# Two token mixers of a two-block network rebuilt as loops over weight pieces, with changes to expert sum, norms and gate

### What does this kernel compute?

```python
def diff_attention_mixer(h, mem, ...):            # 6 heads x 2 maps of 64, 256 keys
    q, k, v, qm = split(h @ w_in)                 # 2560 columns
    s = q @ k.T * scale + bias                    # bias: -slope * distance, chunks of 64 masked
    p = softmax(s)
    o = (p[:, :, 0] - lam * p[:, :, 1]) @ v
    o = rms_norm(o, subln_g) * (1.0 - lam_init)   # per head
    om = memory_attention(qm, mem, ...)           # 4 heads of 64, 256 memory rows
    return concatenate([o, om]) @ w_out

def hgrn2_mixer(h, mem, ...):                     # 6 heads of 128
    q, fz, i, g, qm = split(h @ w_in)             # 3328 columns
    f = lb + (1 - lb) * sigmoid(fz); k = (1 - lb) * sigmoid(-fz)
    o = hgrn2_chunkwise(q, k, i, log(f))          # decayed causal products, chunks of 64
    o = rms_norm(o, out_norm_g) * silu(g)
    om = memory_attention(qm, mem, ...)
    return concatenate([o, om]) @ w_out

def moe_swiglu(h, ...):                           # per expert e, top 2 of 8
    out = out + combine[:, e:e + 1] * ((silu(gt) * up) @ w_down[e])

h = h + sigmoid(rms_norm_2(h, ple_norm_g) @ w_ple_gate) * (p @ w_ple_proj)   # end of a layer
```

### What does the change do?

Both mixers become one loop each. In the first, three pieces are multiplied ahead, and the other seven are set between ten units (six heads of two maps, four memory heads). In the second, the memory heads run beside pieces 4 to 9, and level 0 to 5 of the recurrence beside pieces 7 to 12. `project_add`, `out_columns`, `head_norm`, `mixer_memory`, `attend` and `turn_*` go. The output weights are laid out by pairs of row blocks, so that a product has 512 columns and starts when two blocks of the result are there. The heads' norm is taken per pair of heads in the first mixer, and per tile of 128 tokens, straight from the banks, in the second.

```diff
-        projections(a_in, ["columns"] * 6 + ["rows"] * 3 + ["columns"], ...)
-        attend(HEADS, TRI, ..., maps=2, scalar_finish=True)
-        head_norm(O)
-        mixer_memory(KVA, qm, O, bufs)
-        out_columns(O, KT, GA, a_out)
-        project_add(a_out)
+            for n in range(3):
+                piece_tensor(n, 0, 1)
+            for s in range(N + 2):
+                if s < N:
+                    scores_tensor(s)
+                if 1 <= s <= N:
+                    turn_p_tensor(s - 1)
+                if s in HALVES:
+                    piece_tensor(*HALVES[s])
+                if s in (8, 9):
+                    last = out_tensor(0, 9 - s)
+                if s == 9:
+                    release_out(0, last)
+                if s == 10:
+                    out_tensor(1, 0)
+                if s >= 2:
+                    values_tensor(s - 2)
+                if s == 6:
+                    pair_turn_tensor(0)
+                if s == 9:
+                    pair_turn_tensor(1)
+            release_out(1, out_tensor(1, 1))
+            pair_turn_tensor(2)
+            out_tensor(2, 0)
+            pair_turn_tensor(3)
+            release_out(2, out_tensor(2, 1))
+            for t in range(TT):
+                last = out_tensor(3, t)
```

```diff
-        projections(b_in, ["columns"] * 6 + ["rows"] * 6 + ["columns"], ...)
-            for lv in range(-1, 7):
-                ...
-        mixer_memory(KVB[:, :, :], qm, O, ...)
-        out_columns(O, KT, GB, b_out)
-        project_add(b_out)
+        PIECES = [("f", c) for c in range(3)] + [("m", 0)] + [(kind, c) for kind in "qvg" for c in range(3)]
+            for n in range(13):
+                if 4 <= n < 8:
+                    memory_scores_tensor(n - 4)
+                if 5 <= n < 9:
+                    memory_turn_tensor(n - 5)
+                if n == 7:
+                    level_tensor(-1)
+                if n == 10:
+                    pe.wait_ge(finish_v.sem, finish_v.at(MEM_HEADS))
+                    turn_tile(0, 0)
+                    pair_done(turn_tile(0, 1))
+                piece_tensor(n)
+                if 6 <= n < 10:
+                    memory_values_tensor(n - 6)
+                if n >= 7:
+                    level_tensor(n - 7)
+            out_tensor(0, 0)
+            level_tensor(6)
+            across_tensor()
+            heads_tensor(0)
+            heads_tensor(1)
+            out_tensor(0, 1)
+            ...
+            for j in (1, 2, 3):
+                for t in range(TT):
+                    out_tensor(j, t)
```

```diff
+    def keep_busy(n, count, ops):
+        for _ in range(count):
+            pe.matmul(bank(n), ops[:, 0, 0:P], ops[:, 0:2, :], start=True, stop=True)
     def norm_columns(...):
         def tensor():
+            if meanwhile is not None:
+                meanwhile()
+            if busy:
+                keep_busy(*busy)
             banks_free()
             ...
                 last.then_inc(turned.sem, turned.one())
+            if busy and busy[2] is AH:
+                keep_busy(0, 9, AH)
-    norm_columns(GAINS[:, 4, :], dense_w)
+    norm_columns(GAINS[:, 4, :], dense_w, busy=(0, 16, HH))
-        norm_columns(GAINS[:, 2, :], b_in)
+        norm_columns(GAINS[:, 2, :], b_in, busy=(4, 18, AH))
-        norm_columns(g_moe, moe_w, parts=False, rows=True)
+        norm_columns(g_moe, moe_w, parts=False, rows=True, busy=(2, 16, AH))
-        norm_columns(g_pre, first, (columns_in,), full=True)
+        norm_columns(g_pre, first, (columns_in,), full=True, busy=None if layer else (4, 70, AH))
-        norm_columns(g_ffn, conv_w[layer])
+        norm_columns(g_ffn, conv_w[layer], busy=(0, 30, AH))
-                pe.matmul(bank(2 + h), PICKTS[k % 2][:, t, :], YA[:, h * 512:(h + 1) * 512], start=True,
-                          stop=True).then_inc(
+                pe.matmul(bank(2 + h), PICKRS[k % 2][:, t, :], YH[:, cut], start=True, stop=False)
+                pe.matmul(bank(2 + h), PICKRS[k % 2][:, t, :], YL[:, cut], start=False, stop=True).then_inc(
-        ple_tensor()
-        norm_columns(g_ple, ple_w[layer])
-        projections(ple_w[layer], ["rows"] * 4, ...)
+        norm_columns(g_ple, ple_w[layer], meanwhile=ple_tensor)
+        projections(ple_w[layer], ["rows"] * 4, ..., gate_embedding)
```

More of the change, by code:

```diff
@@ L340, in program @@
         rest_w[layer] += [W.plan([of_layer("w_in", layer, c, 9)]) for c in (8, 5, 6)]
-        out_w[layer] = W.plan([of_layer("w_o", layer, c, 4) for c in range(4)])
+        out_w[layer] = W.plan([of_layer("w_o", layer, c, 4) for c in (2, 3, 0, 1)])
         conv_w[layer] = W.plan([of_layer("conv_ff", layer, c, 3 * FTILES // 2) for c in range(3 * FTILES // 2)])
@@ L407, in program, with norm_columns @@
     DIAG = GC[:, 0, :].rearrange("p (t n) -> p t n", t=TT)
-    def norm_columns(gain, first, loaded=(), parts=True, full=False, rows=False):
+    def keep_busy(n, count, ops):
+        for _ in range(count):
+            pe.matmul(bank(n), ops[:, 0, 0:P], ops[:, 0:2, :], start=True, stop=True)
+    def norm_columns(gain, first, loaded=(), parts=True, full=False, rows=False, meanwhile=None, busy=None):
         begin()
@@ new lines, in differential_mixer, with segments, piece_tensor, scores_tensor @@
+        made = []
+        def segments(s):
+            return TRI if UNITS[s][0] == 2 else FULL
+        def piece_tensor(n, *halves):
+            if halves[0] == 0 and n >= 4:
+                pe.wait_ge(evac.sem, evac.at(n - 3))
+            project_tensor(a_in + n, n, "rows" if PIECES[n][0] == "v" else "columns", halves=halves)
+        def scores_tensor(s):
+            maps, h = UNITS[s]
+            pe.wait_ge(evac.sem, evac.at({2: (2, 2, 6, 6, 9, 9)[h], 1: 4}[maps]))
+            if s:
+                pe.wait_ge(exped.sem, exped.at(groups[s]))
+            for m in range(maps):
+                for q, w, c in segments(s):
+                    if maps == 2:
+                        ops = qT[half(m), h, q * P:(q + 1) * P], kT[half(m), h, 0:w]
+                    else:
+                        ops = qm[half(h % 2), h // 2, q * P:(q + 1) * P], memory_k[half(h % 2), h // 2, 0:w]
+                    last = pe.matmul(bank(m)[:, c:c + w], *ops, start=True, stop=True)
+                last.then_inc(scored.sem, scored.one())
@@ new lines, in turn_p_tensor @@
+        def turn_p_tensor(s):
+            if UNITS[s][0] == 2:
+                pe.wait_ge(p_made.sem, p_made.at(doubles[s] + 1))
+            else:
+                pe.wait_ge(exped.sem, exped.at(groups[s] + 1))
+            if s:
+                pe.wait_ge(p_copied_a.sem, p_copied_a.at(s))
+            for c in range(sum(w // P for _, w, _ in segments(s))):
+                last = pe.transpose(bank(2)[:, c * P:(c + 1) * P], ps[s % 2][:, 0, c * P:(c + 1) * P], IDENT[:, :])
+            last.then_inc(p_turned.sem, p_turned.one())
@@ new lines, in values_tensor @@
+        def values_tensor(s):
+            maps, h = UNITS[s]
+            vw = P if maps == 2 else HD
+            pe.wait_ge(p_copied_a.sem, p_copied_a.at(s + 1))
+            if maps == 2:
+                pe.wait_ge(evac.sem, evac.at((3, 3, 7, 7, 10, 10)[h]))
+            if s:
+                pe.wait_ge(finish_v.sem, finish_v.at(s))
+            col = 0
+            for q, w, _ in segments(s):
+                for k0 in range(0, w, P):
+                    rows_ = (v if maps == 2 else memory_v)[:, k0 // P, h * vw:(h + 1) * vw]
+                    last = pe.matmul(bank(3)[:, q * vw:(q + 1) * vw], pt[s % 2][:, col:col + P], rows_, start=k0 == 0,
+                                     stop=k0 + P >= w)
+                    col += P
+            last.then_inc(valued.sem, valued.one())
@@ new lines, in pair_turn_tensor @@
+        def pair_turn_tensor(j):
+            if j == 2:
+                pe.wait_ge(finish_v.sem, finish_v.at(N))
+            else:
+                pe.wait_ge(rows_v.sem, rows_v.at(2 * (j if j < 2 else 2) + 2))
+            for k in range(2):
+                c = columns_of[j] + k
+                for t in range(TT):
+                    last = pe.transpose(bank(TURNED[j])[:, (k * TT + t) * P:(k * TT + t + 1) * P], O[:, t, c * P:(c + 1) * P],
+                                        IDENT[:, :])
+            last.then_inc(turned.sem, turned.one())
@@ new lines, in out_tensor @@
+        def out_tensor(j, t):
+            c = a_out + j
+            wh, wl, value = W.parts(c)
+            wh, wl = (x.rearrange("p (k n) -> p k n", k=2) for x in (wh, wl))
+            pe.wait_ge(W.low_made.sem, value)
+            pe.wait_ge(hid_low.sem, hid_low.at(j + 1))
+            if j == 0:
+                pe.wait_ge(evac.sem, evac.at(10))
+            cut = slice(t * P, (t + 1) * P)
+            high, low = blocks_of[j]
+            for h in range(2):
+                cols = slice(h * 512, (h + 1) * 512)
+                for k in range(2):
```

(133 more changed lines are left out.)

802 lines of the change are left out of this document (401 added, 401 removed).

### Where does the old version spend its time?

The page is one execution under the profiler, slowest core; times in us unless marked ns, Lnnn a source line. Parts: engine busy times, 40 slices in busy tenths (PEclk is TensorE's granted clock), DMA queues, the critical chain, the costliest instruction groups (busy, mean ns, idle before and its releaser), DMA issues. The chain is left out here.

```text
span 2665.9 us, 33041 instructions
## 1 busy us (share of the span) xinstructions
PE 2349.3 (88%) x13432; PEld 2050.8 (77%) x13433; DVE 1806.1 (68%) x2180; ACT 1338.1 (50%) x1437; POOL 0.2 (0%) x5
## 2 busy tenths in 40 slices
PE   3958999956899999999999999779779978968997
PEld 3947998956787878787878787577679968757995
DVE  3354555474589898888898888645478853548883
ACT  3343333423577777676777677535343333534332
POOL 0000000000000000000000000000000000000000
PEclk9967999976899999999999999989789987978998
DMA  4312554400499999989999999633044432304550
GB/s 178 139 52 69 184 189 159 174 16 32 158 348 351 352 352 344 345 338 357 343 359 350 351 352 353 261 120 143 32 153 182 185 132 88 143 32 154 190 186 36
DMA packets 78814, 551.78 MB, mean 207 GB/s; under 512 B 9834, under 2 KB 10632, under 8 KB 12484
## 3 DMA queue, kind: packets, MB, share of 16 engines
q1 hardware_dynamic: 74160, 540.05, 54.2%
q10 hardware_dynamic: 4500, 9.58, 1.0%
HBM read 548.54 MB, written 1.05 MB: 206 GB/s over the span
## 5 line engine op out<-in xcount | busy, mean ns | idle before, releaser
L131 DVE TENSOR_TENSOR weights_low<-weight_ring,weights_high 128x2048 fp32r<-128x2048 f32 x504 | 1152.4, 2291 | 350.8 <-ACT weights_high L121 341.5
L121 ACT CAST weights_high<-weight_ring 128x2048 fp32r<-128x2048 f32 x504 | 960.0, 1908 | 165.9 <-PE banks L149 131.4
L147 PE MATMUL banks<-weights_high,hidden_columns_high 128*128 128x512 f32 (+1 forms) x1680 | 609.6, 363 | 33.6 <-DVE hidden_columns_low L375 11.5
L149 PE MATMUL banks<-weights_high,hidden_columns_low 128*128 128x512 f32 (+1 forms) x1680 | 589.8, 351 | 0.0
L148 PE MATMUL banks<-weights_low,hidden_columns_high 128*128 128x512 f32 (+1 forms) x1680 | 589.3, 351 | 0.0
L147 PE MATMUL banks<-hidden_columns_high,weights_high 128*128 128x256 f32 x1312 | 376.4, 287 | 36.2 <-DVE hidden_columns_low L842 20.3
L147 PEld LDWEIGHTS banks<-weights_high,hidden_columns_high 128*128 128x128 f32 x1680 | 329.8, 196 | 77.1 <-issue 30.6
L148 PE MATMUL banks<-hidden_columns_low,weights_high 128*128 128x256 f32 x1312 | 375.6, 286 | 0.0
L149 PE MATMUL banks<-hidden_columns_high,weights_low 128*128 128x256 f32 x1312 | 375.3, 286 | 0.0
L148 PEld LDWEIGHTS banks<-weights_low,hidden_columns_high 128*128 128x128 f32 x1680 | 330.1, 196 | 37.0 <-issue 3.4
L149 PEld LDWEIGHTS banks<-weights_high,hidden_columns_low 128*128 128x128 f32 x1680 | 328.7, 196 | 38.7
(11 more groups left out here) (355 smaller groups left out, 1906.9 us busy)
## 6 DMA issues: line engine op xcount, KB each, us to landing
weight_ring<-in_moe_ff SPq DMA_DIRECT2D x336, 1024.0 KB, 5.9
weight_ring<-in_conv_ff SPq DMA_DIRECT2D x66, 1024.0 KB, 4.8
weight_ring<-in_dense_ff SPq DMA_DIRECT2D x33, 1024.0 KB, 4.8
weight_ring<-in_w_in SPq DMA_DIRECT2D x18, 1024.0 KB, 4.8
weight_ring<-in_b_w_in SPq DMA_DIRECT2D x13, 1024.0 KB, 4.8
weight_ring<-in_a_w_in SPq DMA_DIRECT2D x10, 1024.0 KB, 4.8
weight_ring<-in_cmp_w SPq DMA_DIRECT2D x8, 1024.0 KB, 4.8
weight_ring<-in_w_o SPq DMA_DIRECT2D x8, 1024.0 KB, 5.9
```

Source lines behind the costliest of these rows:

```text
L121: act.copy(self.high[:, s % PARTS, :], self.raw[:, c % RAWS, :]).then_inc(self.high_made.sem, self.high_made.one())
L131: vec.tensor_tensor(self.low[:, s % PARTS, :], self.raw[:, c % RAWS, :], f32(self.high[:, s % PARTS, :]), ALU.subtract).then_inc(self.low_ ...
L147: pe.matmul(to, lh, rh, start=first, stop=False)
L149: return pe.matmul(to, ll, rh, start=False, stop=last)
```

### How long did it take before?

| what | us |
|---|---|
| median of 3 runs | 2666.52 (2662.49 to 2669.41) |
| profiled execution, own time | 2667.3 |
| its span | 2665.9 |
| TensorE busy | 2349.3 (88%) |
| VectorE busy | 1806.1 (68%) |
| ScalarE busy | 1338.1 (50%) |
| mean granted clock of TensorE | 0.922 of full speed |

### Faster or slower?

Change in run time: -5.3%.

The changed kernel takes 2524.30 us (median of 4 runs, 2522.11 to 2527.33) against 2666.51 us, a ratio of 0.9468 (95% interval 0.9452 to 0.9485). It is 142 us faster. The profiled execution has a span of 2523.2 us.

What follows compares the result with a forecast made beforehand. Where the change acts, waits between engines were taken to bound the kernel, not any one engine's work. The gains summed to 118 us, taken as 112 us after stalls, giving 2555 us, range 2520 to 2598.

Steps and rivals of the forecast that it cites:

- First mixer about 130 us against 157, a gain of 27 us.: First mixer: TensorE work laid between pieces, 12 steps of about 9 us and 20 us tail; gain 27 us.
- Second mixer 170 us against 226, a gain of 56 us.: Second mixer: 145 us of TensorE work plus some 25 us of serial tail; gain 56 us.
- VectorE's work fits under it.: Second mixer: VectorE's 33 + 73 + 12 us fit under the 170 us.
- Hiding the embedding's product and the last gate multiplications, 16 us.: After the convolved feed-forward: hiding the product the norm waited for and gate multiplications; about 8 us per layer, 16 us.
- Held-up clock, 12 us.: Norm transposes, run below full clock: holding the clock up gives about 2 us in each of six norms, 12 us.
- Expert sums 7 us.: Experts: product of the expert sums, 30.3 us, about halved; counted as 7 us because weights stream beside it.
- Fixed queues lose 6 us to stalls.: Whole kernel: queues in a fixed order lose some of the 118 us gain to stalls, leaving 112 us.
- The strongest way to slower: New loops: TensorE waits for whole VectorE and ScalarE chains, 22 steps cost 7 us more each; 2700 us; slower 0.03.

### Why was the prediction right, and where its terms were off?

The forecast was faster, 2555 us, 2520 to 2598 us. The kernel took 2524.3 us: 142 us gained where 111.5 us were forecast. The direction and the mechanism held, and nearly every gain was put too small.

**The main cause.** The two mixers gave 101 of the 142 us. TensorE sat idle for 94 us in their two stages before and for 29 us after. Half of the 101 us is the order, shown by runs that undo it alone. With the second mixer's pieces multiplied first and every instruction kept, the kernel took 2567.6 us, 43 us more, and the stage 200.2 instead of 160.9 us, 39.2 us more. The same in the first mixer made its stage 11.9 us longer. So 51 us come from setting pieces between the links of the chains. The other 50 us stay without it: they are in the parts that were rewritten, and only 8 us of them, the early start of the first mixer's output product, were tested apart.

In the second mixer the clock is the smaller part of what the order gives. With its pieces first and TensorE kept near full clock (0.96) by matmuls that nobody reads, the stage still took 191.7 us. So about 31 of the 39 us are covered waits and about 8 us are clock.

**"First mixer about 130 us against 157, a gain of 27 us."** Right in mechanism; the stage gained 37.6 us. The forecast's own terms give more than it states: three pieces of 5.7 us, 12 steps of 9 us and a tail of 20 us are 145 us and a gain of 12 us; the 130 us leave out the pieces ahead. That they lie nearer to the 119.9 us measured over the same stretch is in part luck. The steps and the tail were mis-sized. From the first unit's scores to the tenth's, nine steps took 68.9 us, 7.7 us each: 8.1 to 8.7 us with a whole piece in all steps but the first, 6.7 to 6.8 us with half a piece or a part of the output product. From there to the end it took 36.3 us, where three more steps and the tail were to take 47 us. I put the gain down to the pieces between the units alone, and that was wrong: with all pieces first the stage took 146.2 us, so only 11.9 us come from there. With the output product behind the units too it took 154.0 us, another 7.9 us. The last 17.9 us, to the 172.0 us of before, are in the rewritten parts: one pass over the scores for bias and maximum instead of two, weights that are scaled only once after the values, one loop for the attention heads and the memory heads, a norm per pair of heads, and products of 512 columns. The traces place 12 us of them in the units (7.0 us of these are a wait of TensorE for the heads' norm, which stood between the two kinds of heads) and 7 us between the last unit and the output product. Which part gives how much was read, not tested.

**"Second mixer 170 us against 226, a gain of 56 us."** 63.8 us. The 145 us of TensorE's work were near (149.9 us busy after); the 25 us for a tail that stays serial were too many, since TensorE idled for 11.0 us in the whole stage. Of the 63.8 us, 39.2 us hang on the order of the pieces. The other 24.6 us stay without it. The traces place them behind the last level: from the product across chunks to the next norm it is 72.1 us before, where the memory heads stand alone in it, and 36.9 us in the kernel with its pieces first. There the memory heads run ahead of the levels, and the stretch from the last piece to that product is 10.2 us longer for it. This too was read and not tested.

**"VectorE's work fits under it."** It did: 109.2 us busy in a stage of 160.9 us. But it is what sets the step once TensorE has nothing else: with the pieces first and TensorE at full clock, a level still took 5.7 us, of which 2.9 us were matmuls, and VectorE was busy for 14.93 of 15.00 us.

**"Hiding the embedding's product and the last gate multiplications, 16 us."** The term was half of what came. The two convolved feed-forward stages, at whose end the product stood, lost 22.7 us and the two gate stages 10.2 us. I had counted 8 us a layer, though the wait alone was 12.88 us: before, the norm's squares began only when the product was done, now they run beside it, and the wait of the square is 2.75 us. The product itself went from 9.8 us, in part at a granted clock of 0.50, to 7.1 us at 1.00. The matmuls ahead of the norm add next to nothing here: without them the two feed-forward stages are 2.4 us longer and the two gate stages 3.0 us shorter.

**"Held-up clock, 12 us."** Matmuls that nobody reads, around six norms, were to raise the clock for the norms' transposes. Without these matmuls the kernel took 2532.8 us, 8.5 us more, with intervals that touch. The 12 us were right as busy time of the transposes (52.9 us without, 41.3 us with), and wrong as time of the kernel. By stages, leaving out the experts and the dense stage, the matmuls are worth 2.2 us in sum: the second mixer gained 5.2 us and the feed-forwards 2.4 us, but the first layer's mixer, with 70 of them, lost 2.3 us and the gate stages 3.0 us. The rest of the 8.5 us lies mostly in the experts' stage, whose time differs by as much between kernels that have them, so that the number is near in part by luck. In the gate stages no such matmuls stand; with them elsewhere the first products of the first gate stage ran at a mean clock of 0.68 over 4 us, without them at 1.00. Why was not tested.

**"Expert sums 7 us."** The product that puts an expert's sum back into the rows was to be about halved by its split into a high and a low part, and its time on TensorE fell from 30.3 to 19.0 us. I took a discount because the weights stream beside it at 350 GB/s, but TensorE is busy for 97% of this stage, and its busy time fell by 13.6 us. The stage is 13.1 us shorter in the profiled pair. In the six variants, which all have these products, it took 1042.3 to 1045.8 us, so 7 to 13 us is what can be said. The old product was not put back alone, so the cause is read from the traces.

**"Fixed queues lose 6 us to stalls."** One such loss is in the trace and I had not named it. The dense stage is 3.3 us longer: the mixer no longer splits the next stage's weights ahead, so the first product there waits 5.13 us for the low part. The granted clock was 0.50 over the 4 us behind that wait, and 1.00 at the same place before. In this row of the timeline after, the time in brackets is the wait:

```profile
224.50 0.55 PE L147 MATMUL banks<-hidden_columns_high,weights_high 128*128 128x256 f32 x1 [5.13 <-DVE weights_low L131]
```

The strongest way to slower, 7 us more for each of 22 looped steps and 2700 us (its terms give 2709 us), had its opposite: no step of the first loop was longer than 8.7 us.

### What carries over to other kernels?

When a stage is a chain between engines and its neighbour is a stream of products that nothing waits for, set the stream between the links of the chain. The idle time of the busy engine says how much can be covered (here 33.6 us with the pieces first, 11.0 us with the pieces between), and the clock adds to it. Before crediting the order for the whole gain, undo the order alone: of a rewritten stage that got 37.6 us shorter, only 11.9 us hung on it. Matmuls that only keep the clock up must fit into the wait that they fill: 8 of them took 1.4 us off a step of 7.1 us, 20 made it no shorter. And busy time that they save is not yet time of the kernel: the transposes became 11.6 us shorter, the kernel, outside the experts, about 2 us. Two groups of instructions that take turns must be counted together: their busy times overlap.

### What did the runs show of the hardware?

A level of the recurrence is 24 instructions of plain float32 matmuls of 128x128. They took 2.84 to 2.94 us where the granted clock was 1.00, and 4.57 us where its mean over the group was 0.61 to 0.62. Time and clock multiply to the same in both (4.57 x 0.62 is 2.83), so these groups slowed down in proportion to the clock.

Within a group of 4.57 us both levels of the clock (1.2 and 2.4 GHz) are seen. With the second mixer's pieces first and nothing added, in the group that starts at 542.03, the clock was 0.97 in the first 0.57 us, 0.50 from 542.60 to 545.60 and 0.78 behind that, and 1.00 in the wait that followed. The group came after a wait of 1.69 us, and those behind it, after waits of 2.09 and 2.52 us, look alike (0.62). With eight matmuls as filling between the groups and waits of 0.4 to 0.9 us, the clock was 1.00 from 535 to 565. The Trainium skill, "TensorE: Matmul & The Clock Gate", section "What's actually happening", says that the clock is set by how busy TensorE has been recently and has two levels; the runs here agree, with 4.57 us against 2.94 us for the same 24 instructions, and with a mean granted clock of 0.86 and 0.96 in the two stages.

Four instructions of the plain float32 product of 128x512 covered 1.88 us of TensorE, and the four that make the same product from a high and a low part covered 1.09 us, both at a granted clock of 1.00.
